# Two transformer blocks in one kernel: turned blocks and products interleaved one block apart in the second block's attention

**Profile.** The page is one execution under the profiler, slowest core; times in us unless marked ns, Lnnn a source line. Parts: engine busy times, 40 slices in busy tenths (PEclk is TensorE's granted clock), DMA queues, the critical chain, the costliest instruction groups (busy, mean ns, idle before and its releaser), DMA issues.

```text
span 2037.8 us, 25916 instructions
## 1 busy us (share of the span) xinstructions
PE 1985.7 (97%) x9460; PEld 1575.4 (77%) x9460; DVE 941.1 (46%) x1502; ACT 730.8 (36%) x1211; POOL 796.4 (39%) x333
## 2 busy tenths in 40 slices
PE   7999899999999999999999999999999999999998
PEld 6778565688888888888888888776657888888887
DVE  6762655333642464467661105677993341201211
ACT  5233456433431242333313324435544342321321
POOL 4364321144454345435544443231122524444442
PEclk9999999999999999999999999999999999999999
DMA  6355021134757477548633342232122423343341
GB/s 179 83 125 134 21 61 34 36 94 113 185 132 200 119 191 198 142 123 205 174 94 84 102 105 67 67 72 53 32 52 52 104 73 93 93 108 89 93 109 56
DMA packets 156614, 211.16 MB, mean 104 GB/s; under 512 B 15432, under 2 KB 133736, under 8 KB 156392
## 3 DMA queue, kind: packets, MB, share of 16 engines
q1 hardware_dynamic: 142280, 167.34, 33.0%
q10 hardware_dynamic: 14240, 42.54, 7.0%
HBM read 206.69 MB, written 2.10 MB: 102 GB/s over the span
## 4 chain that ended last, share of the span: by engine, by line
PE 48%; issue 31%; POOL 13%; DVE 6%; ACT 1%; DMA 1%; POOLq 0%; ACTq 0%; SPq 0%; DVEq 0%
PE ps L626 15%; PE ps L628 15%; PE ps L627 15%; POOL wlo L590 12%; DVE top L2208 1%; DVE score L2210 1%; DVE ps L2099 1%; PE ps L1044 1%; PE ps L669 1%; PE ps L1067 0%; DMA xrow<-in_x 0%; PE ps L793 0%; PE ps L1087 0%; PE ps L674 0%; DVE score L2193 0%
## 5 line engine op out<-in xcount | busy, mean ns | idle before, releaser
L590 POOL TENSOR_TENSOR wlo<-raw,whi 128x1024 fp32r<-128x1024 f32 (+1 forms) x317 | 781.1, 2479 | 1182.5 <-ACT whi L1336 1160.3
L626 PE MATMUL ps<-hhi,whi 128*128 128x512 f32 x1488 | 590.6, 397 | 5.5 <-DVE hlo L1848 3.3
L628 PE MATMUL ps<-hhi,wlo 128*128 128x512 f32 x1488 | 581.2, 391 | 0.0
L627 PE MATMUL ps<-hlo,whi 128*128 128x512 f32 x1488 | 581.1, 391 | 0.0
L1336 ACT ACTIVATE whi<-raw 128x1024 fp32r<-128x1024 f32 x309 | 316.3, 1054 | 367.9 <-PE ps L628 357.0
L626 PEld LDWEIGHTS ps<-hhi,whi 128*128 128x128 f32 x1488 | 280.7, 189 | 69.8 <-issue 9.3
L628 PEld LDWEIGHTS ps<-hhi,wlo 128*128 128x128 f32 x1488 | 280.4, 188 | 59.4
L627 PEld LDWEIGHTS ps<-hlo,whi 128*128 128x128 f32 x1488 | 280.9, 189 | 57.6 <-issue 1.4
L626 PE MATMUL ps<-hidhi,whi 128*128 (+1 forms) x608 | 236.6, 389 | 0.0
L628 PE MATMUL ps<-hidhi,wlo 128*128 (+1 forms) x608 | 236.5, 389 | 0.0
L627 PE MATMUL ps<-hidlo,whi 128*128 (+1 forms) x608 | 236.5, 389 | 0.0
(11 more groups left out here) (377 smaller groups left out, 2428.6 us busy)
## 6 DMA issues: line engine op xcount, KB each, us to landing
raw<-in_ffn_w SPq DMA_DIRECT2D x264, 256.0 KB, 3.8
raw<-in_w_in SPq DMA_DIRECT2D x154, 256.0 KB, 3.9
trig<-in_ada_w ACTq DMA_DIRECT2D x72, 512.0 KB, 4.5
raw<-in_w_up SPq DMA_DIRECT2D x64, 256.0 KB, 3.9
raw<-in_w_down SPq DMA_DIRECT2D x64, 256.0 KB, 3.9
raw<-in_w_out SPq DMA_DIRECT2D x32, 256.0 KB, 3.9
xrow<-in_x ACTq DMA_DIRECT2D x4, 512.0 KB, 6.8
raw<-in_cmp_k_w SPq DMA_DIRECT2D x8, 256.0 KB, 3.7
```

The source lines that it names most:

```text
L590: last = pool.tensor_tensor(lo, src, hi.bitcast(F32), ALU.subtract)
L626: pe.matmul(out_, lhi, rhi, start=first, stop=False)
L627: pe.matmul(out_, lhi, rlo, start=False, stop=False)
L628: return pe.matmul(out_, llo, rhi, start=False, stop=last)
```

**Starting point.**

- median of 3 executions: 2039.96 us (2035.51 to 2039.96)
- profiled execution, its own time: 2039.96 us
- its span: 2037.8 us
- TensorE (PE) busy: 1985.7 us, 97%
- VectorE (DVE) busy: 941.1 us, 46%
- ScalarE (ACT) busy: 730.8 us, 36%
- GpSimd (POOL) busy: 796.4 us, 39%
- granted clock of TensorE, mean: 0.99

**Task.**

```python
def fox_attention(q, k, v, log_f):          # per block of 128 queries
    s = jnp.einsum('bqhd,bkhd->bhqk', qb, k) * scale
    s = s + Fq[..., None] - F[:, :, None, :]
    p = jax.nn.softmax(jnp.where(mask[None, None], s, -jnp.inf), axis=-1)
    return jnp.einsum('bhqk,bkhd->bqhd', p, v)

def dsa_attention(q, k, v, iq, ik, iw, top_k):
    dots = jnp.einsum('bqhd,bkd->bqhk', iqb, ik) * idx_scale
    score = jnp.einsum('bqh,bqhk->bqk', iwb, jax.nn.relu(dots))
    _, sel = lax.top_k(jnp.where(admissible[None], score, -jnp.inf), top_k)
    ...
    p = jax.nn.softmax(s, axis=-1)          # over the selected keys
    return jnp.einsum('bhqk,bqkd->bqhd', p, vg)

    merged = jax.nn.sigmoid(ga) * (ya @ w_br_fox) + jax.nn.sigmoid(gb) * (yb @ w_br_dsa)
    return merged @ w_out
```

**Modification.** TensorE (pe) no longer goes through the turns of a half, then filler, then its products. It goes block by block: turn j, a part of the filler, product j - 1; index scores and the second pair of scores come in the middle. ScalarE (sc) does the exponentials of a half ahead of the copies of that half, and the gate of the filler's first units after the second exponentials. Rounds 0 and 1, which turn nothing, keep their order on TensorE. VectorE's code stays as it is.

```diff
--- before.py
+++ after.py
@@ -1100,18 +1100,22 @@
                         index_unit(2 * r)
                     if r < n:
                         score_pair(r, 0)
-                    half = (nb + 1) // 2
-                    for part, blocks in enumerate((range(half), range(half, nb))):
-                        if part == 1:
+                    if r < 2:
+                        filler(r, 0, quarters // 2)
+                    for j in range(nb + 1):
+                        if j == (nb + 1) // 2:
                             if 2 * r + 1 < len(UNITS):
                                 index_unit(2 * r + 1)
                             if r < n:
                                 score_pair(r, 1)
-                        for j in blocks:
+                        if r < 2:
+                            filler(r, quarters // 2, quarters)
+                            continue
+                        if j < nb:
                             turn(r - 2, j)
-                        filler(r, quarters * part // 2, quarters * (part + 1) // 2)
-                        for j in blocks:
-                            values(r - 2, j)
+                        filler(r, quarters * j // (nb + 1), quarters * (j + 1) // (nb + 1))
+                        if j >= 1:
+                            values(r - 2, j - 1)
 
             def down(name, ahi, alo, ready, ready0, banks_free):
 
@@ -1607,15 +1611,18 @@
                         outputs(r // 2 - 2)
                     if 2 * r < len(UNITS):
                         index_relu(2 * r)
-                    half = (nb + 1) // 2
-                    for part, blocks in enumerate((range(half), range(half, nb))):
-                        if part == 1 and 2 * r + 1 < len(UNITS):
-                            index_relu(2 * r + 1)
-                        for j in blocks:
+                    if r < n:
+                        exponentials(r, 0)
+                    for j in range(nb + 1):
+                        if j == (nb + 1) // 2:
+                            if 2 * r + 1 < len(UNITS):
+                                index_relu(2 * r + 1)
+                            if r < n:
+                                exponentials(r, 1)
+                            filled(units[:-1])
+                        if j < nb:
                             copy_turned(r - 2, j)
-                        if r < n:
-                            exponentials(r, part)
-                        filled(units[:-1] if part == 0 else units[-1:])
+                    filled(units[-1:])
                 outputs(7)
 
             def forget():
```

**Forecast.** TensorE is 97% busy overall, but VectorE paces the attention rounds touched. Minus 1 us for hidden copy waits plus 2 us for starved VectorE, on 2040, gave 2041 us; range 2034 to 2048.

**After the run.** Change in run time: +0.63%.

The changed kernel takes 2050.75 us (median of 4, 2048.44 to 2051.06) against 2039.51 us before (median of 4), a ratio of 1.0063 with a 95% interval of 1.0048 to 1.0079: 11.2 us slower. The profiled execution has a span of 2049.9 us, 12.1 us more than before.

What follows compares the result with a forecast made beforehand.

Steps and rivals of the forecast that it cites:

- the mechanism, and one of its places: Rounds 2 to 4, detailed in round 3: copies behind exponentials delay products, moving the next scores from 1427.46 to about 1429.5.
- the starving of VectorE: Rounds 2 to 4, without filler: late scores may starve VectorE for up to 1 us each, summed as plus 2 us.
- the slack ahead of one pair of scores: Scores after round 3's products: VectorE wants them at 1430.30, so about 2.8 us of slack shrink to nearly nothing.
- in rounds with filler the lag is covered: Rounds with filler: the lag was claimed to be covered; no loss was counted there.
- minus 1 us for hidden copy waits: Products waiting for copies in rounds 2 to 4, 2.6 us: the one-block lag hides 1 to 2, entered as minus 1.
- a finer order of the same work as free: TensorE's block-by-block order with filler slices: the change adds no work and removes none; no cost was entered.

**Why the prediction was wrong.**

The prediction was that VectorE paces the stage, that ScalarE's new order would let it starve for up to 1 us in each of three rounds, and that the sum would be lost in the spread: 2041 us, at most 2048. Measured was 2050.75 us against 2039.51 us, ratio 1.0063 (1.0048 to 1.0079).

**The main cause** is ScalarE's new order, exponentials ahead of the copies of their half. With this part of the change alone the kernel took 2050.07 us against 2039.24 us before; with the copies of each half put back ahead of its exponentials in the changed kernel it took 2043.14 us against the same 2039.24 us. The copies are ready to run, since the blocks they copy have been turned, but the exponentials ahead of them wait for maxima from VectorE. Products stood 10.4 us waiting for copies, against 3.1 us before, and 18.9 us with ScalarE's part alone. With its block turned 5 us earlier, a copy in round 12 started only behind exponentials that had stood 3.38 us waiting for a maximum, and behind a weight split of 1.05 us that the change had put there too. "ScalarE/VectorE/GpSimdE queues are strict FIFO", as the Trainium skill has it (PSUM — Partial Sum Buffer, section Engine vs sequencer instructions); the trace of that copy agrees.

**Right: the mechanism, and one of its places.** The prediction named the copy behind the exponentials, the product behind the copy and the next scores behind the product. In the two rounds without filler that follow the opening (rounds 2 and 3) this cost 24.18 - 19.11 = 5.1 us, and with the old order in rounds 2 to 4 alone the kernel took 2046.22 us, so these rounds hold nearly half of the loss.

**Mis-sized: the starving of VectorE.** The prediction summed it to 2 us, from the slack ahead of one pair of scores, those between rounds 3 and 4. That slack was 1.8 us and not 2.8, since the first maximum starts 1.05 us behind the first scores even where VectorE stands waiting for them. And it left out that the second scores of a round, too, stand behind a product, and that one late pair of scores makes the next maxima late and so the next exponentials and copies. From its first maxima of round 2 to those of round 4 VectorE took 1430.30 - 1409.79 = 20.5 us before. After the change round 4's first maxima are this line of the timeline, so it took 1436.37 - 1412.58 = 23.8 us, 3.3 us more in two rounds:

```profile
1436.37 0.43 DVE L2106 CUSTOM_DVE_ANT_0 ps<-ps,cmask 128x256 f32<-128x256 f32 x1 [0.60 <-PE ps L1054]
```

The maxima now start 1.05 us behind round 4's first scores, in place of 2.8 us: TensorE has lost its lead over VectorE too, and that makes up the 5.1 us. In round 4 itself the loss was nil, where the prediction had counted up to 1 us.

**Wrong: "in rounds with filler the lag is covered".** Round 12 has two units of filler and took 11.55 us in place of 9.54 us even without a fall of the clock. Filler cannot cover a copy that waits behind a maximum which comes later than the filler ends. That this is the larger part is seen in rounds 12 and 13 together: 18.2 us before, 21.4 us with ScalarE's part of the change alone, 18.6 us with TensorE's new order and the copies first. TensorE's part adds a gap of another kind: with a third of the filler in front of the second scores, where there was a half, and the first product moved behind them, the scores stood 0.97 us waiting for their bank.

**Wrong: minus 1 us for hidden copy waits.** These waits grew, as said above. With the copies first the lag left the wait for them at 2.5 us, against 3.1 us before, and the exponentials as the longer waits; there was hardly anything to hide.

**Left out: the price of slicing.** The prediction took a finer order of the same work as free. With TensorE's new order and the copies first the kernel was still 1.0020 (1.0010 to 1.0030) of the time before; with the filler put back into two pieces as well, and the lag kept, it was 0.9995 (0.9986 to 1.0005), though its clock was also better: a median of 0.993 over its runs against 0.990 before, and in its trace three falls fewer in the stage, worth up to 4 us. In the last two rounds, where TensorE has no idle time, 10 more changes between transposes, filler and products cost 1.35 us, 0.14 us each. The prediction looked at idle time only, and this loss is in busy time.

**Left out: the clock.** TensorE's granted clock falls now and then for 3.4 us from its level of 2.4 to that of 1.2 GHz. It does not explain the 11.2 us: the mean over the whole span is 0.990 before and after. In the stage the changed kernel has four such falls in place of three. One of them, in round 2, came right behind an idle stretch of 1.53 us before a product. Of the seven profiled kernels, the two with the exponentials first in round 2 have a fall there and the five others have none. A fall cost 1.4 us in round 0, 0.8 us in round 14 and nothing in round 12, where TensorE had idle time; what it cost in round 2 isn't shown. The Trainium skill (TensorE: Matmul & The Clock Gate, section What's actually happening) has the same two levels and ties them to how busy the engine has been; by that rule idle time costs more than itself, and the trace agrees in round 2. In other rounds falls and idle time don't go together so plainly: TensorE idles 3.0 to 3.3 us in round 4 in all seven, and only three of them have a fall at its end or right behind it.

What stays open is how the parts add up. ScalarE's part alone costs as much as the whole change, so TensorE's part costs nothing on top of it, but 4 us when the copies come first; the two stand in each other's waits. What the weight split ahead of the last copies costs by itself was not tested. How much of a difference between two kernels is falls of the clock, and what sets their number, isn't settled. And with the lag kept, the copies first and the filler in two pieces, round 14 still lost some 2 us to waits that round 14 of the kernel before doesn't have.

**What to carry to other kernels.**

On an engine that takes its instructions in order, put first what can already run: a copy whose source is ready doesn't belong behind an exponential whose operand comes from the busiest engine, even if that exponential is nearer to the critical path. Before work is cut finer to fill gaps, count the changes of kind on the filling engine and price them (0.14 us each here); a gap that the bottleneck engine causes will not close. And estimate a delay in a chain that runs round the engines (scores, maxima, exponentials, copies, products, scores) for every link in it that recurs, not for one.

**What the runs showed of the hardware beyond that.**

- A change between transposes, three-pass matmuls and products on TensorE took about 0.14 us that show as busy time and not as a wait, over 4 and over 10 extra changes alike.
- TensorE's granted clock stood at its lower level for 3.4 us (6.8 us in some cases) at a time. Such a fall cost 1.4 us of a 12.4 us round in which TensorE was busy, and nothing in an 11.56 us round in which it had 1.7 us to spare. How many fall into the stage differs from kernel to kernel, from none to four, which moves a single profiled time by some microseconds without any change in the work. It can move a median too: with the copies first and the filler in two pieces the granted clock was 0.993 in the median of ten runs, against 0.990 before.
